# Reordered first loads, low weights of blocks 2 to 5 on VectorE, and normalised first blocks taken tile by tile

**Trace summary.** How to read it: one execution, slowest core, us unless ns; L and a number is a source line. 1 busy time by engine, 2 the same in 40 slices (tenths; PEclk the granted TensorE clock), 3 DMA queues, 4 the chain that set the end, 5 groups by cost and what they waited for, 6 DMA issues and landing times.

```text
span 1070.2 us, 12737 instructions; the slowest of 8 cores (1064.4 to 1070.2 us)
## 1 busy us (share of the span) xinstructions
PE 1007.3 (94%) x4918; PEld 851.1 (80%) x4918; DVE 760.5 (71%) x884; ACT 454.6 (42%) x601; POOL 640.6 (60%) x356
## 2 busy tenths in 40 slices
PE   6889999999999999998798999899999997899997
PEld 5668888887887878997788999899779995556553
DVE  3987999999999999995696012867210778778731
ACT  5554545446464545533452002422213454565422
POOL 1359697878797897976985454545333354555300
PEclk6999999999999999998899999999999998899999
DMA  8301112111121111156644212121221133333550
GB/s 252 98 21 60 54 59 73 53 45 57 57 73 40 54 59 61 67 162 193 184 136 129 77 60 79 41 78 60 62 75 43 58 118 99 118 116 121 182 191 21
DMA packets 27996, 95.90 MB, mean 90 GB/s; under 512 B 3360, under 2 KB 3872, under 8 KB 27808
## 3 DMA queue, kind: packets, MB, share of 16 engines
q1 hardware_dynamic: 22032, 77.33, 23.5%
q10 hardware_dynamic: 5904, 17.76, 5.2%
HBM read 88.79 MB, written 6.29 MB: 89 GB/s over the span
## 4 chain that ended last, share of the span: by engine, by line
PE 47%; DVE 30%; POOL 9%; issue 8%; ACT 3%; DMA 2%; DVEq 0%; SPq 0%; ACTq 0%; POOLq 0%
PE psum L573 31%; DVE psum L1419 15%; PE psum L718 6%; POOL part L489 5%; PE psum L831 3%; PE psum L754 2%; POOL W_lo L456 2%; DVE Y L1446 2%; PE psum L592 2%; DVE prob L1570 2%; DMA W_raw<-in_w 2%; PE psum L813 1%; DVE XN L1327 1%; PE psum L791 1%; POOL GLU L497 1%
## 5 line engine op out<-in xcount | busy, mean ns | idle before, releaser
L456 POOL TENSOR_TENSOR W_lo<-W_raw,W_hi 128x1024 fp32r<-128x1024 f32 x121 | 307.9, 2551 | 164.6 <-ACT W_hi L907 162.0
L573 PE MATMUL psum<-U,W_hi 128*128 128x512 f32 (+1 forms) x1536 | 385.5, 373 | 18.4 <-DVE U L1332 5.8
L1419 DVE SCALAR_TENSOR_TENSOR psum<-glu,vecs,psum 128x720 f32<-128x720 f32 x336 | 326.9, 973 | 11.9
L573 PEld LDWEIGHTS psum<-U,W_hi 128*128 128x128 f32 x1536 | 280.8, 191 | 65.9 <-DVE U L1332 8.1
L489 POOL TENSOR_TENSOR part<-part,prod 128x720 f32<-128x720 f32 x112 | 199.5, 1781 | 65.0 <-ACT prod L996 55.7
L573 PE MATMUL psum<-U,W_lo 128*128 128x512 f32 (+1 forms) x768 | 222.4, 371 | 0.0
L573 PEld LDWEIGHTS psum<-U,W_lo 128*128 128x128 f32 x768 | 143.2, 191 | 21.0
L996 ACT ACTIVATE prod<-glu,vecs 128x720 f32<-128x720 f32 x112 | 96.9, 890 | 86.7 <-POOL part L489 86.7
L573 PE MATMUL psum<-UK,W_hi 128*128 128x352 f32 x512 | 116.6, 330 | 15.1 <-ACT TMP L1012 6.1
L573 PEld LDWEIGHTS psum<-UK,W_hi 128*128 128x128 f32 x512 | 88.5, 192 | 18.6 <-DVE YR L1450 6.4
L907 ACT ACTIVATE W_hi<-W_raw 128x1024 fp32r<-128x1024 f32 x91 | 94.1, 1051 | 9.5 <-DMA W_raw<-in_w 7.5
(11 more groups left out here) (189 smaller groups left out, 1473.7 us busy)
## 6 DMA issues: line engine op xcount, KB each, us to landing
W_raw<-in_w SPq DMA_DIRECT2D x122, 512.0 KB, 3.7
W<-in_w SPq DMA_DIRECT2D x18, 512.0 KB, 6.2
z_dram<-TMP ACTq DMA_DIRECT2D x16, 352.0 KB, 2.3
cos<-z_dram ACTq DMA_DIRECT2D x8, 352.0 KB, 3.6
sin<-z_dram ACTq DMA_DIRECT2D x8, 352.0 KB, 3.8
H<-in_xkT ACTq DMA_DIRECT2D x1, 2816.0 KB, 13.1
XF<-in_xT ACTq DMA_DIRECT2D x4, 512.0 KB, 11.1
XF<-in_xT SPq DMA_DIRECT2D x4, 512.0 KB, 17.3
```

What stands on the lines that cost most here:

```text
L456: pool.tensor_tensor(W_lo[:, n % PARTS, :], W_raw[:, n % RAWS, :], W_hi[:, n % PARTS, :].bitcast(F32), ALU.subtract).then_inc(w_split, 1)
L573: last = pe.matmul(acc[:, to:to + n_cols], w[:, n % PARTS, cols], xs, start=start and j == 0, stop=stop and j == 2)
L1419: dve.scalar_tensor_tensor(out=CONV, in0=src, scalar=vec(V_CW + c * TAPS + j), in1=acc, op0=ALU.mult, op1=ALU.add).then_inc(conv_step, 1)
```

**Old kernel.**

| what | value |
|---|---|
| time, median of 3 runs | 1087.45 us (1072.38 to 1184.24) |
| profiled execution: its time / its span | 1071.98 us / 1070.2 us |
| spans of the 8 cores | 1064.4 to 1070.2 us |
| busy: PE, DVE, POOL, ACT | 94%, 71%, 60%, 42% of the span |
| chain that ended last | PE 47%, DVE 30%, POOL 9%, issue 8%, ACT 3%, DMA 2% |
| 0 to 12 us: PE busy, granted clock, DMA | 7.12 us, 0.94, 221 GB/s |
| 12 to 22 us: PE busy, granted clock, DMA | 5.84 us, 0.50, 263 GB/s |
| 22 to 40 us: PE busy, DVE busy, granted clock | 18.00, 17.79 us, 0.84 |
| 40 to 66 us: PE busy, DVE busy, granted clock | 21.85, 25.01 us, 0.93 |
| 300 to 400 us: PE busy, DVE busy, granted clock | 97.83, 96.15 us, 1.00 |

**Computes.**

```python
def mixer_a(u, w_in, conv_w, conv_b, ln_g, ln_b, w_out):
    a, b, z = jnp.split(u @ w_in, 3, axis=-1)
    glu = a * jax.nn.sigmoid(b)
    y = lax.conv_general_dilated(glu, conv_w[:, None, :], ...)   # width 31, per channel
    y = jax.nn.silu(layernorm(y + conv_b, ln_g, ln_b))
    return (y * jax.nn.silu(z)) @ w_out

# layer 0:  u = rmsnorm(x, norm_g[0]);  h = x + mixer_a(u, ...)
# then a gated embedding, shared keys and values, layer 1 (dilated attention), a second gated embedding
```

**Modification.** SyncE now queues x tiles 1 to 7 in order behind the first weight block; ScalarE's queue carries x tile 0 and then weight block 1. VectorE makes the low parts of blocks 2 and 3 after the raw tiles, and those of 4 and 5 between normalised tiles 4 and 6; GpSimd keeps block 1 and starts its first products once block 5 is done. TensorE takes blocks 2 and 3 one tile at a time, both blocks for each. ScalarE rounds block 1 ahead of raw tile 1.

```diff
+DVE_LOW = (0, 2, 3, 4, 5)
 @block.sync
-                if n == 2:
-                    for k in range(3, KT, 2):
+                if n == 1:
+                    for k in range(1, KT):
                         sp.dma_start(XF[:, k, :], xT[:, k, :]).then_inc(x_in[k], 16)
                     sp.wait_ge(x_in[KT - 3], 16)
+                    continue
                 if n >= RAWS:
                     sp.wait_ge(w_split, n - RAWS + 1)
                 sp.dma_start(W_raw[:, n % RAWS, :], w_in[n * P:(n + 1) * P, :]).then_inc(w_in_s[n % RAWS], 16)
-                if n == 0:
-                    sp.dma_start(XF[:, 1, :], xT[:, 1, :]).then_inc(x_in[1], 16)
 @block.gpsimd
             pool.wait_ge(w_split, 1)
-            for n in range(1, PARTS):
-                low(n)
+            low(1)
+            pool.wait_ge(w_split, max(DVE_LOW) + 1)
             for c in range(CT):
                 n = AT0["b", c] + PARTS
-                low(n)
+                if n not in DVE_LOW:
+                    low(n)
                 if c:
                     add_products(c - 1, *STAGES[2])
-                low(n + 1)
+                if n + 1 not in DVE_LOW:
+                    low(n + 1)
                 add_products(c, *STAGES[0])
 @block.tensor
-            for n, k in steps:
-                n += 2
+            for k, n in [(k, n) for k in range(KT) for n in (2, 3)]:
                 pe.wait_ge(n_lo, k + 1)
                 pe.wait_ge(w_split, n + 1)
 @block.scalar
-            for k in range(0, KT, 2):
-                act.dma_start(XF[:, k, :], xT[:, k, :]).then_inc(x_in[k], 16)
+            act.dma_start(XF[:, 0, :], xT[:, 0, :]).then_inc(x_in[0], 16)
+            act.dma_start(W_raw[:, 1, :], w_in[P:2 * P, :]).then_inc(w_in_s[1], 16)
...
             for k in range(KT - 3):
+                if k == 1:
+                    weights_hi(1)
                 raw_high(k)
-                if k < 2:
-                    weights_hi(k)
+                if k == 0:
+                    weights_hi(0)
                 raw_square(k)
 @block.vector
-            dve.wait_ge(w_hi_act, 1)
-            dve.tensor_tensor(W_lo[:, 0, :], W_raw[:, 0, :], W_hi[:, 0, :].bitcast(F32), ALU.subtract).then_inc(w_split, 1)
+            def low(n):
+                assert n in DVE_LOW
+                dve.wait_ge(w_hi_act, n + 1)
+                if n:
+                    dve.wait_ge(w_split, n)
+                dve.tensor_tensor(W_lo[:, n % PARTS, :], W_raw[:, n % RAWS, :], W_hi[:, n % PARTS, :].bitcast(F32),
+                                  ALU.subtract).then_inc(w_split, 1)
+            low(0)
...
             dve.memset(glu[:, :, :, 0:PAD], 0.0).then_inc(glu_pad, 1)
+            low(2)
+            low(3)
...
             norm(0, XF, R0[:, :], V_NORM, (XN[:, 0, :], XN[:, 1, :]), U[:, 0:KT, :], U[:, KT:2 * KT, :],
-                 {1: root_b, 2: root_a, 3: gate_first})
+                 {1: root_b, 2: root_a, 3: gate_first, 4: lambda: low(4), 6: lambda: low(5)})
```

**After the run.** Run time went down by 0.73%.

| what | before | changed |
|---|---|---|
| median of 19 runs each | 1075.38 us (1071.45 to 1184.24) | 1071.24 us (1065.09 to 1152.74) |
| ratio, 95% interval | | 0.9927 (0.9898 to 0.9957) |
| span of the profiled cores, median of 8 | 1068.5 us | 1063.05 us |

0.73% of 1,075 us is 7.8 us (4.6 to 11.0 us by the interval). The spans come from one execution of each kernel; their medians fell by 5.5 us, which lies within the interval.

A forecast was written before the change was run, and what follows sets the result against it. The prediction took VectorE's nearly unbroken convolutions, from first tap to end, as the bound, with TensorE waiting for it. 5 us from loads plus 4 us from the norm-to-tap stage, off 1072 us, gave 1063 us, range 1053 to 1075.

The forecast's parts named there:

- the gain is the shift of the first tap, carried to the end: VectorE's convolutions: an earlier first tap, from 85.96 us, is carried unchanged to the end; nothing behind it gets shorter.
- the loads are worth 5 us: Start of the kernel: weight block 1 lands earlier, TensorE's dense run starts near 17 us instead of 21.99, 5 us sooner.
- VectorE's adds: VectorE from 22 to 40 us: adds and raw parts, 17.79 us busy of 18, keep the norm from moving beyond 37.5 us.
- two collisions fall away in the norm: Norm on VectorE: two collisions with GpSimd's W_lo vanish, about 4 us; two low parts of about 1.2 us come: 1.6 net.
- products that start later: Norm to first tap: fewer collisions with GpSimd's products, which now start later, may give 2 to 3 us more.
- 4 us for the stage from norm to tap: Norm to first tap: the sum kept for the whole stage, as late products and block 6's low part hold the tap.
- the late products: Before the first tap: GpSimd's later products, with block 6's low part, hold the tap, so only 4 us is kept.
- the forecast 9 us: Whole kernel: 5 us from the loads plus 4 us from the norm-to-tap stage, off the undisturbed 1072 us.
- TensorE's tile order lies beside the path: TensorE's blocks 2 and 3: the new order removes TensorE's own waits, which lie beside the path; no gain counted.
- the held products might cost more than the change wins: GpSimd's products held until block 5 chain with ScalarE's two product buffers, delaying the tap at worst some 10 us: about 1082 us.

**Why the prediction was right.**

**The main cause.** The kernel became 0.73% faster (ratio 0.9927, 0.9898 to 0.9957) because VectorE's first convolution tap starts 7.9 us earlier (76.95 instead of 84.87 us, medians of the cores), and the 400 us of convolutions behind it are a nearly unbroken chain on VectorE. Most of the 7.9 us, 5.5 us, is the norm starting earlier, and it is the load order that does it: with that alone put back the norm starts 4.5 us later again. Another 2.0 us come from the stretch between the norm's start and the tap. They need two things together: VectorE making the low weights, and GpSimd's wait, which holds its first five products until the parts of block 5 are done. (These are medians of the eight cores, which need not add up.)

**That the gain is the shift of the first tap, carried to the end: right.** The last convolution ended 7.1 us earlier for a tap 7.9 us earlier. The opposite trial agrees: 5.0 us of extra VectorE work behind the first channel arrived as 4.5 us at that end and raised the time by 0.64% (6.9 us, with intervals that leave room for 4.5). "Carried unchanged" is slightly too much: from first tap to end took 405.2 to 405.5 us in all kernels with the low weights on VectorE and nothing added, and 404.7 us in all with them on GpSimd. Most of these 0.5 to 0.8 us lie in the first taps of the 16 channel groups: on core 4 they took 28.95 us together in the changed kernel and 28.28 us before, the very first 3.03 instead of 2.63 us. TensorE, busy 94% of the span, is not what sets the end: it waited at least 3.5 us for the last channel's sums before, after, and with the extra VectorE work.

**That the loads are worth 5 us: right; the norm came 5.5 us earlier, and putting them back cost 4.5 us.** The second weight block landed 16.14 us after its issue before, behind the first block and an x tile on SyncE's queue while ScalarE's queue brought four x tiles, and 8.8 us after it (same core) when only x tile 0 lay ahead of it on ScalarE's queue. ScalarE and GpSimd had its parts ready before TensorE asked for them, so the dense run of matmuls began at 16.1 instead of 22.2 us (medians of the cores) and the norm at 36.98 instead of 42.48 us. With the load order alone put back (and ScalarE's turn for the second block with it) the norm started at 41.47 us, the rest of the stage stayed the same to 0.1 us, and the ratio rose to 0.9979. VectorE's adds had been named as what keeps the norm from moving further. They do not: on core 4 of the changed kernel the last add ended at 28.45 us, and the matmuls of the statistics came at 30.45 us, in their turn, in TensorE's unbroken run. That run now took 16.8 us up to there instead of 15.3 (medians), and what it waits for at its start is VectorE's low part of x tile 1 (1.3 to 2.6 us over the cores). The Trainium skill, "DMA: Bandwidth & Descriptors", section "Issuing engines are not separate DMA queues", says that loads of all issuing engines interleave on the same 16 DMA engines. The trace agrees: with eight of the ten loads on one queue they moved no slower (251 GB/s over the first 22 us on core 2, 240 on core 4 before); what changed is which of them came first.

**That two collisions fall away in the norm: the mechanism was right, the accounting was not.** The norm indeed got 6.6 us shorter (24.88 instead of 31.48 us). But the two terms, some 4 us for GpSimd's low weights less 2.4 us for doing them on VectorE, and 2 to 3 us for products that start later, were taken as separate gains that add up. They do not. With the low weights on VectorE and no wait, GpSimd's products ran into the norm instead (four operations of 2.65 to 2.76 us) and the tap came 41.95 us behind the norm's start; with the wait and the low weights on GpSimd it came 42.40 us behind; with neither 42.12 us; only with both 39.95 us.

**The mis-sized term: 4 us for the stage from norm to tap, measured 2.0 us.** Two chains meet at the low part of block 6, behind which GpSimd adds two more products and the tap starts. One is norm, TensorE, sigmoid, high part of block 6; the other is GpSimd's five products. Before, they ended close together: by the medians the products 34.96 us behind the norm's start and the high part 35.31 us, with GpSimd waiting 0.4 us for it on four cores and 2.0 us on three. Core 4 is one of the three:

```profile
77.37 1.03 ACT L1042 ACTIVATE SIG<-psum 128x1024 f32<-128x1024 f32 x1 [3.56 <-PE psum L573]
...
79.42 2.42 POOL L456 TENSOR_TENSOR W_lo<-W_raw,W_hi 128x1024 fp32r<-128x1024 f32 x1 [1.99 <-ACT W_hi L907]
```

The change shortened the norm by 6.6 us. The five products started 23.82 us behind the norm's start, 1.6 us later than before, but ran closer together, in 10.1 us instead of 12.7, and ended 33.94 us behind it. So their chain moved by only 1.0 us and became the later one: the norm had ended 6 us before ScalarE turned to the sigmoid, and 4.6 us of the 6.6 us lie unused. Shortening one chain alone gained nothing. With the low weights on VectorE and no wait the products ended 32.41 us behind the norm's start, but the high part of block 6 only 35.69 us behind it; with the wait and the low weights on GpSimd the products ended 35.92 us behind it. The prediction named the late products as what holds the tap, but not that they would eat more than half of the gain. The time does not tell the forecast 9 us from the tap's 7.9 us (interval 4.6 to 11.0 us); that the sum came near owes something to the loads' giving a little more than their term. Taking the wait away is no way to get it back, as the 41.95 us show; whether a later wait than ScalarE's first products and an earlier one than block 5 would do better was not tried.

**That TensorE's tile order lies beside the path: right.** With the old order put back the tap stayed 39.95 us behind the norm's start, and TensorE still waited 3.4 us for ScalarE after blocks 2 and 3. This rests on the stages alone; no time of that kernel could be compared.

**That the held products might cost more than the change wins: did not happen.** The wait costs the products 5.9 us of start and saves the norm 6 us of collisions (24.88 against 30.83 us); with it the tap is 2.0 us earlier.

**What to carry to other kernels.**

Look for the engine whose chain runs unbroken to the end of a stage and ask what starts it; a few microseconds won before that start are kept, and 94% busy on another engine says nothing against it. Loads go in the order of first use, counted over all queues, with the one that most engines wait for near the head. Where two helper chains meet, shortening one is worth only the distance to the other, here 0.4 to 2.0 us: draw both, and do not price collisions of the same two engines one by one. Here taking away either kind alone gained nothing at the tap, and taking away both gained 2.0 us.

**What the runs showed of the hardware.**

VectorE operations that read two SBUF tensors did not slow down beside GpSimd but stood still until its operation was over: before, a scaled tile of 1.27 us begun at 46.33 us beside a GpSimd subtraction of 46.11 to 48.53 us ended at 49.62 us, 1.09 us after it. It works the other way too: with the low weights on GpSimd and its products held back, a GpSimd subtraction of 2.4 us begun at 52.05 us, while VectorE was at work, ended at 57.02 us, 2.26 us after a run of VectorE operations that ended at 54.76 us; and VectorE's next tile, begun at 54.68 us, then took 3.42 us. Three operations of that run began after the subtraction, the first at 52.34 us, and went ahead of it all the same. The convolution's taps 2 to 22, whose running sum lies in PSUM, took 0.97 us each with GpSimd at work nearly all the while; the first tap, which reads two SBUF tensors, took 2.6 to 3.0 us on the first channel. The Trainium skill, "SBUF — State Buffer", section "Who interferes with whom", states that a VectorE instruction with two SBUF inputs contends with a GpSimd instruction that reads SBUF, and that one with at most one SBUF input, outside the 2-port modes, does not; the Trainium skill, same page, section "Summary: rules for kernel authors", says that the second one to issue blocks fully until the first finishes. The traces agree in these cases, but for the three VectorE operations that began after GpSimd's subtraction and were not held up by it.

TensorE's granted clock was 0.50, the lower of its two levels (1.2 of 2.4 GHz), from 12 to 22 us on the cores shown, core 4 before and core 2 of the changed kernel. It is not the same on all: core 2 had 0.67 there before, and core 4 of the changed kernel 0.88. From 22 to 40 us it was 0.84 on core 4 and 0.91 on core 2 before, and 1.00 on both in the changed kernel, where matmuls ran almost without a gap from 16.9 us (core 2) and 15.4 us (core 4) on instead of from about 22 us. On core 4 before, four matmuls with 512 columns took 2.04 us at 21.99 us, at the lower level, and 1.07 us at 30.20 us, at the higher one.
